# Rotary rows exchanged by DMA instead of a permutation matmul, first weights loaded without a wait, fewer norms with squares added on GpSimd

**Trace summary.** The page is one execution under the profiler, slowest core; times in us unless marked ns, Lnnn a source line. Parts: engine busy times, 40 slices in busy tenths (PEclk is TensorE's granted clock), DMA queues, the critical chain, the costliest instruction groups (busy, mean ns, idle before and its releaser), DMA issues.

```text
span 4092.2 us, 68050 instructions; the slowest of 8 cores (4080.4 to 4092.2 us)
## 1 busy us (share of the span) xinstructions
PE 3846.0 (94%) x23366; PEld 1926.9 (47%) x23366; DVE 2094.4 (51%) x3643; ACT 1574.8 (38%) x2521; POOL 694.1 (17%) x932
## 2 busy tenths in 40 slices
PE   4999899999999989999989999999998998999998
PEld 2555444444455544444445554444445555444443
DVE  3764354344765445443587544544347654463335
ACT  3456452112345644111345564411133555541113
POOL 1000331001300133000320013310032002320002
PEclk9999999999999999999999999999999999999998
DMA  5212603222421352322283135132234124322224
GB/s 141 45 27 42 97 7 57 37 39 46 64 45 23 55 85 60 50 42 39 42 230 45 23 58 81 16 52 39 38 52 65 30 33 70 56 40 38 39 39 119
DMA packets 137908, 225.90 MB, mean 55 GB/s; under 512 B 48496, under 2 KB 48880, under 8 KB 132976
## 3 DMA queue, kind: packets, MB, share of 16 engines
q0 software_dynamic: 94464, 172.01, 27.5%
q1 hardware_dynamic: 43120, 49.54, 4.1%
HBM read 367.77 MB, written 16.78 MB: 94 GB/s over the span
## 4 chain that ended last, share of the span: by engine, by line
PE 82%; DVE 8%; issue 4%; DMA 3%; ACT 2%; POOL 1%; DVEq 0%; SPq 0%; ACTq 0%; POOLq 0%
PE pp L248 69%; PE pp L412 4%; PE pp L390 2%; PE pp L258 2%; DMA wb<-wst 2%; PE pp L374 1%; DVE bX L927 1%; DVE tF L1028 1%; PE pp L439 1%; POOL bX L1286 1%; DVE hT L927 1%; DVE bC L1037 1%; PE pp L515 1%; DMA outT<-hT 1%; DVE U L1019 1%
## 5 line engine op out<-in xcount | busy, mean ns | idle before, releaser
L248 PE MATMUL pp<-bX,wb 128*128 128x512 bf16 x6656 | 1495.9, 380 | 48.9 <-DVE bC L1037 46.3
L248 PEld LDWEIGHTS pp<-bX,wb 128*128 128x128 bf16 x6656 | 638.8, 98 | 844.7 <-issue 110.1
L248 PE MATMUL pp<-bA,wb 128*128 128x512 bf16 x4608 | 1031.3, 382 | 2.2 <-DVE bC L1037 1.9
L972 DVE TENSOR_TENSOR hT<-pp,hT 128x512 f32<-128x512 f32 x768 | 523.3, 690 | 821.0 <-PE pp L248 820.3
L1266 POOL DMA_DIRECT2D wb<-wst x656 | 349.2, 533 | 3035.5 <-PE pp L248 2603.9
L875 ACT ACTIVATE tF<-pp 128x512 f32<-128x512 f32 x512 | 305.8, 597 | 1227.2 <-PE pp L248 1191.1
L248 PEld LDWEIGHTS pp<-bA,wb 128*128 128x128 bf16 x4608 | 449.6, 98 | 561.1 <-issue 40.5
L816 ACT ACTIVATE E<-pp 128x1024 bf16<-128x1024 f32 (+3 forms) x640 | 538.4, 893 | 331.9 <-PE pp L390 168.9
L1221 DVE TENSOR_TENSOR bA<-tF 128x512 bf16<-128x512 f32 x512 | 352.7, 694 | 491.8 <-ACT tF L875 491.7
L1286 POOL TENSOR_TENSOR bX<-bX 128x512 f32<-128x512 f32 (+1 forms) x266 | 341.9, 1299 | 316.5 <-ACT bX L616 300.4
L616 ACT ACTIVATE bX<-hT 128x512 f32<-128x512 f32 (+1 forms) x432 | 259.8, 626 | 332.3 <-DVE hT L972 293.5
(11 more groups left out here) (98 smaller groups left out, 2224.9 us busy)
## 6 DMA issues: line engine op xcount, KB each, us to landing
wb<-wst POOLq DMA_DIRECT2D x656, 256.0 KB, 3.7
hT<-xT SPq DMA_DIRECT2D x16, 1024.0 KB, 12.5
outT<-hT SPq DMA_DIRECT2D x16, 1024.0 KB, 6.0
bC<-memT SPq DMA_DIRECT2D x2, 1024.0 KB, 14.0
bV<-xT SPq DMA_DIRECT2D x1, 2048.0 KB, 7.6
bC<-xT SPq DMA_DIRECT2D x1, 2048.0 KB, 7.8
bA<-obw SPq DMA_TRANSPOSE x64, 2.4
U<-lamg SPq DMA_DIRECT2D x1, 384.0 KB, 9.9
```

The lines of the kernel that those rows point to most:

```text
L248: mm = pe.matmul(ps[bank], lhsT=w(k), rhs=src(k), start=(n == 0), stop=(n == KC - 1))
L972: dve.tensor_tensor(out=hT[:, t, ci, :], in0=ps[bank_of[key]], in1=hT[:, t, ci, :], op=ALU.add).then_inc(*E.done("res", key))
```

**Old kernel.**

| | us |
|---|---|
| lowest, median and highest of 3 runs | 4092.7, 4255.49, 4556.25 |
| the profiled execution's own time | 4093.52 |
| its span on core 3, the slowest | 4092.2 |
| TensorE matmuls busy in the span | 3846.0 (94%) |
| VectorE, ScalarE, GpSimd busy | 2094.4, 1574.8, 694.1 |
| weight queue's share of the 16 DMA engines | 27.5% |
| SyncE's queue's share | 4.1% |
| TensorE's share of the chain that ended last | 82% |

**Reference program.**

```python
xn = rms_norm(h, norm_mix_g[l])
proj = xn @ w_in[l]                       # q, k, v and three parts of a gated convolution
q = apply_partial_rotary(q, cos, sin)     # on 16 of the 64 rows of a half-head:
k = apply_partial_rotary(k, cos, sin)     #   [r1*c - r2*s, r2*c + r1*s, rest]
...
h = h + mixed @ w_mix_out[l]              # differential attention beside the convolution
h = h + cross_attention(rms_norm(h, norm_x_g[l]), memn, w_xq[l], w_xkv[l], w_xo[l])
f = rms_norm(h, norm_ffn_g[l]) @ w_ff1[l]
h = h + jnp.square(jax.nn.relu(f)) @ w_ff2[l]
```

**Patch.** The permutation matmul is gone. For each of the 128 groups SyncE issues four DMAs of 8 rows each, from the bf16 copy `Eb` to one of four buffers `swap` (they lie in `Ost`, cleared to zero once a layer). VectorE multiplies `swap` by the sine table, whose sign now holds the minus, two groups later. The copy into `Eb` waits until the four DMAs of two groups before have landed. The projection uses all 8 PSUM banks. The first six weight chunks are issued at once and no longer after the first tile of x; SyncE holds back tile 1 of x until the second chunk has landed. In `added`, the norms of 8 tiles no longer have their squares added by GpSimd (tiles 2 and 3 ahead of each second layer, tiles 0 and 1 ahead of the second sequence, tiles 0 and 1 of the first final norm). The lambdas, the memory projections between and behind attention, and the first mix chunks are put in another order, and two pairs of memory values share a bank.

```diff
             if kind == "mix":
-                return L[1] > 0 or (L[0] > 0 and t < 2)
-            return kind == "ffn" or (kind == "fin" and t < 2)
+                return L[1] > 0 and t < 2
+            return kind == "ffn" or (kind == "fin" and L == NSEQ - 1 and t < 2)
...
# TensorE
-                        group(key, lambda k: w[:, k, :], lambda k: bX[:, k, cols(t)], ("cosm", key), SIX,
+                        group(key, lambda k: w[:, k, :], lambda k: bX[:, k, cols(t)], ("cosm", key), ALL,
                               lambda k: ("xn", (nk, t, k)))
-                        if held is not None:
-                            rotate(held)
-                        held = key
...
-            def rotate(key):
-                n = rotated[0]
-                rotated[0] += 1
-                need("const", 1)
-                pe.wait_ge(*E.at("copied", key))
-                rb = take_bank(("rot", key), ("sinm", key), (6, 7))
-                pe.matmul(ps[rb], lhsT=permb[:], rhs=Eb[n % 2][:, 0:TC], start=True, stop=True).then_inc(*E.done("rot", key))
...
# ScalarE
-                        e_free[n % 2] = ("rot", key)
+                        e_free[n % 2] = ("swapped%d" % (n % 4), (key, 3))
                         copied(key, Eb[n % 2][:, 0:TC], ps[bank_of[key]])
...
# VectorE
+            def finish(n, key):
+                c8, t = key[2:]
+                dst = bA[:, c8 // 2 + 4 * (c8 % 2), cols(t)]
+                dve.wait_ge(*E.at("swapped%d" % (n % 4), (key, 3)))
+                dve.wait_ge(*E.at("cosm", key))
+                dve.tensor_tensor(out=swap[n % 4], in0=swap[n % 4], in1=ropeS[:, cols(t)], op=ALU.mult).then_inc(*E.done("sinm", key))
+                dve.wait_ge(*E.at("sinm", key))
+                dve.tensor_tensor(out=dst, in0=dst, in1=swap[n % 4], op=ALU.add).then_inc(*E.done("rope", key))
...
                         dve.tensor_tensor(out=dst, in0=ps[bank_of[key]], in1=ropeC[:, cols(t)], op=ALU.mult).then_inc(*E.done("cosm", key))
-                        dve.wait_ge(*E.at("rot", key))
-                        if n % 2 in last_rope:
-                            dve.wait_ge(*E.at("rope", last_rope[n % 2]))
-                        last_rope[n % 2] = key
-                        dve.tensor_tensor(out=e1, in0=ps[bank_of["rot", key]], in1=ropeS[:, cols(t)], op=ALU.mult).then_inc(*E.done("sinm", key))
-                        dve.wait_ge(*E.at("sinm", key))
-                        dve.tensor_tensor(out=dst, in0=dst, in1=e1, op=ALU.add).then_inc(*E.done("rope", key))
+                        held.append((n, key))
+                        if len(held) > 2:
+                            finish(*held.pop(0))
...
# GpSimd, start
-            pool.wait_ge(*E.at("x_in0_0", 0))
             for g in range(NSLOT):
                 load(g)
...
# SyncE
+            sp.wait_ge(*E.at("w_in1", 1))
             x_in(0, 1)
+            rope_in(0)
             x_in(0, 2)
-            rope_in(0)
             x_in(0, 3)
...
+            def swap_rows(key, n):
+
+                L, c8, t = key[1:]
+                sp.wait_ge(*E.at("copied", key))
+                if n >= 4:
+                    sp.wait_ge(*E.at("rope", swapped[n - 4]))
+                for i, (to, frm) in enumerate(((0, 8), (8, 0), (64, 72), (72, 64))):
+                    sp.dma_start(out=swap[n % 4][to:to + 8, :], in_=Eb[n % 2][frm:frm + 8, 0:TC]).then_inc(*E.landed("swapped%d" % (n % 4), (key, i)))
...
             for s, l in layers():
                 L = (s, l)
+                sp.wait_ge(*E.at("swap_zero", L))
+                for tiles in (LO, HI):
+                    for c8 in range(8):
+                        for t in tiles:
+                            key = ("qk", L, c8, t)
+                            swap_rows(key, len(swapped))
+                            swapped.append(key)
                 for qc, hh in BLOCKS:
                     sp.wait_ge(*E.at("obw", (L, qc, hh)))
```

More of the change, by code:

```diff
@@ L30 @@
 C_GMIX, C_GX, C_GFFN, C_GFIN, C_GMEM, C_CONVW, C_INVF, C_INVFLO = 0, 16, 32, 48, 56, 64, 88, 91
[L31 removed]
+C_IDENT, C_MASK, NCONST = 96, 224, 352
 LAMG = 4 * 64 + 128
@@ L101, in program @@
                  "cst_in", "lamg_in", "cmat_in", "mem_in", "pos_in", "rope_in", "turned", "next_in"]
+        names += ["swapped%d" % i for i in range(4)]
         names += ["w_in%d" % i for i in range(NSLOT)]
@@ L127, in program @@
         neglam = sb("neglam", [128, DEPTH], F32)
-        lams = sb("lams", [128, 4], F32)
+        lams = sb("lams", [128, 8], F32)
         Ost = sb("Ost", [128, 1024], F32)
@@ L145, in program @@
         angi = tF[3].bitcast(I32)[:, 384:512]
-        rope_packed = [Eb[1][:, i * 128:(i + 1) * 128] for i in range(2)]
+        rope_packed = [Eb[1][:, i * 128:(i + 1) * 128] for i in range(3)]
+        swap = [Ost.bitcast(BF16)[:, i * TC:(i + 1) * TC] for i in range(4)]
         WK = bV[:, 0:KC * 1024].rearrange("p (i c) -> p i c", i=KC)
@@ L208, in take_bank @@
                 return bank
-            ALL, SIX, FILL = tuple(range(8)), tuple(range(6)), (7,)
+            ALL, FILL = tuple(range(8)), (7,)
             def need(name, key):
@@ L320, in evac @@
             def evac(what, c8):
-                return "copied" if what == "xk" or c8 >= 6 else "moved"
+                if what == "xk":
+                    return "copied", (what, L_of[0], c8)
+                return "moved", (what, L_of[0], c8 - c8 % 2 if c8 < 4 else c8)
             def project_mem(L, what, c8, ring):
@@ L326, in project_mem @@
                 key = (what, L, c8)
-                bank = take_bank(key, (evac(what, c8), key), ring)
+                L_of[0] = L
+                c0 = 0
+                if what == "xv" and c8 in (1, 3):
+                    bank, c0 = bank_of[what, L, c8 - 1], MEM
+                else:
+                    bank = take_bank(key, evac(what, c8), ring)
                 for k in range(KC):
                     need("xn", (("mem", L[0]), 0, k))
-                    mm = pe.matmul(ps[bank][:, 0:MEM], lhsT=w[:, k, :], rhs=memn[:, k * MEM:(k + 1) * MEM],
+                    mm = pe.matmul(ps[bank][:, c0:c0 + MEM], lhsT=w[:, k, :], rhs=memn[:, k * MEM:(k + 1) * MEM],
                                    start=(k == 0), stop=(k == KC - 1))
@@ L356, in between @@
                         yield
-                for c8 in range(2):
+                for c8 in (0, 2):
                     project_mem(L, "xv", c8, FILL)
+                    project_mem(L, "xv", c8 + 1, FILL)
                     yield
@@ L362, in between @@
                     yield
-                for c8 in range(2, 6):
+                for c8 in range(4, 8):
                     project_mem(L, "xv", c8, FILL)
@@ L371, in scores @@
                 if STEPS[2 * m][2] >= 4 * STEPS[2 * m][0]:
+                    need("const", 1)
                     for n in (2 * m, 2 * m + 1):
@@ L418, in pe_program @@
             touched = set()
+            L_of = [None]
             def x_scores(L, t, extra, behind=None):
@@ L473, in extra_lo @@
                     elif what:
-                        ssq(what[1], what[2], SIX)
+                        ssq(what[1], what[2], ALL)
                 project(L, nk, LO, extra_lo)
@@ L525, in mix @@
                     chunk_end[g] = ("mm", key)
-                project_mem(L, "xv", 6, ALL)
-                project_mem(L, "xv", 7, ALL)
-                for c8 in range(5):
+                tag = lambda ci: ("mix", L, HI, ci)
+                for c8 in (0, 1):
                     project_mem(L, "xk", c8, ALL)
-                held = [take_chunk(L, W_MIX + ci, ("mix", L, HI, ci)) for ci in range(3)]
+                held = [take_chunk(L, W_MIX + ci, tag(ci)) for ci in (0, 1)]
+                mix(held[0], 0, 2)
+                mix(held[1], 1, 2)
+                for c8 in (2, 3):
+                    project_mem(L, "xk", c8, ALL)
+                held.append(take_chunk(L, W_MIX + 2, tag(2)))
+                mix(held[2], 2, 2)
+                project_mem(L, "xk", 4, ALL)
                 for ci in range(3):
-                    mix(held[ci], ci, 2)
+                    mix(held[ci], ci, 3)
                 for c8 in range(5, 8):
                     project_mem(L, "xk", c8, ALL)
-                for ci in range(3):
-                    mix(held[ci], ci, 3)
                 for ci in range(3, KC):
@@ L652, in sines @@
             def sines(s):
-                for i in range(2):
-                    act.wait_ge(*E.at("angle", (s, i)))
+                for i in range(3):
+                    act.wait_ge(*E.at("angle", (s, i % 2)))
                     if i == 0 and e_free[1] is not None:
                         act.wait_ge(*E.at(*e_free[1]))
-                    act.activation(out=rope_packed[i], in_=angf[1 + i], func=AF.Sin, scale=float(2 * np.pi)).then_inc(*E.done("sin", (s, i)))
+                    act.activation(out=rope_packed[i], in_=angf[1 + i % 2], func=AF.Sin,
```

(87 more changed lines are left out.)

20 lines of the change are left out of this document (8 added, 12 removed).

**Forecast.** TensorE was taken to set the pace before, and one copy buffer's round after, at 2.4 us a group. The terms +59 +16 +15 +13 -13 -17 -10 -6 gave +57 us on 4093, so 4150 us, range 4055 to 4280.

**After the run.** Run time went up by 3.1%.

| | before | after |
|---|---|---|
| executions compared, us | 4092.7, 4105.02 | 4233.85, 4220.06 |
| ratio of these, 95% interval | | 1.0313 [1.0214, 1.0411] |
| span of core 5, us | 4087.7 | 4217.9 |
| its mean granted TensorE clock | 0.985 | 0.968 |

The change makes the kernel 3% slower.

A forecast was written before the change was run, and what follows sets the result against it.

The forecast's parts named there:

- TensorE's pace and the worth of the matmul: 128 rotary groups: TensorE starts one every 1.94 us; removing the permutation matmul's 0.21 us is worth at most 27 us.
- The period of the exchange: Rotary groups: 2.0 us of issues, a buffer round of 4.8 us for two groups, 2.4 us a group; TensorE loses 59 us.
- The tail: Attention's first exponential waits for the last group's transfer and VectorE work: about 4 x 4 = 16 us lost.
- The sequence change: Between the sequences SyncE is busy until 2122.5 us and the exchanges queue behind it: about 15 us more.
- The gains elsewhere: Outside the exchange: earlier weights -13, GpSimd's waits -17, added squares +13 and the new order -6 us.
- Early weights: At the start, the first weights come about 13 of the 19.9 us earlier: -13 us.
- GpSimd's waits: The 17.6 us of waits for GpSimd mostly go: -17 us.
- the squares: Squares for the norms add 56 matmuls of about 0.23 us: +13 us.
- the order: The new order saves perhaps 6 us of the waits on weights: -6 us.
- The waits on the copy: First layer: TensorE already waited 27.1 us on the copy, of which some 10 us now hide: -10 us.
- The opposite case: Issues cost about 0.35 us, landings stay hidden, period falls to 1.73 us: -27 us, no tail loss, about 4050 us.

**Why the prediction was right in direction and too low in size.**

**The main cause.** The kernel became 3% slower (ratio 1.0313 [1.0214, 1.0411]) because SyncE could not issue the exchanges as fast as TensorE makes the groups. Each of the 128 groups needs four issues of 0.624 us, 2.8 us with the gaps, where TensorE takes 1.73 us for the matmuls and took 1.94 with the permutation matmul. With the permutation matmul put back alone, core 5's span fell from 4217.9 to 4042.5 us and the kernel took 4051.07 us, below the kernel before (4089.1 in that session). With twice the copy buffers it stayed at 4188.75, and SyncE did not wait once within the projection of either second layer. With twice the copy buffers and one set of four issues for two groups, of twice the bytes each, TensorE ran at 1.73 us a group in the second layer, and the span was 4095.5.

The Trainium skill, "Perfetto Trace Analysis", section "Optimizing DMA Performance", names this case: a kernel can be bound by the issuing engine's sequencer, whose track is then solid with DMA slices. This trace agrees: in the second layer 128 issues of 0.624 us fill 80 of SyncE's 97.44 us, and 80 of 90.35 with twice the buffers. The share of SyncE's queue in the 16 DMA engines was 4.3% over core 5's span all the while, so the engines that move the data show nothing of it. The Trainium skill, "DMA: Bandwidth & Descriptors", section "Rules for kernel authors", advises to coalesce many small transfers. The kernel with one set of issues for two groups agrees, with 92 us less span than the one with the same four buffers and a set for each group.

**The sum.** The prediction added up to 57 us over before: 80 for the exchange (pace, tails, sequence change, less the waits it would hide) and -23 for the rest. On core 5 it was 130 us: 175 for the exchange, measured against the kernel with the matmul put back, and -45 for the rest. Of the 175, about 128 are pace and tails, 30 the sequence change, and 17 lie outside the four projections.

**TensorE's pace and the worth of the matmul.** The prediction said that TensorE sets the pace at 1.94 us a group and that the matmul is worth 0.21 of it, at most 27 us. That step held: with one set of issues for two groups, a group took 1.73 us.

**The period of the exchange: the mis-sized term, and the step that failed.** It was put at 2.4 us a group, 59 us in all. Measured were 3.05 us in the second layer (97.44 / 32). Two steps of the estimate failed. The issues were put at 0.50 us each, 2.0 for four, although the similar issues read from the trace had taken 0.53 to 0.66; they took 0.624, and 0.667 with the gap behind each. And half the round of one copy buffer was taken for the period, as if nothing else could limit it. The round itself came out nearly as predicted: 0.6 us for the copy, 0.1, 2.6 for the issues and a median of 1.55 from the last issue's end to the copy that waited give 4.9 us, against 4.8. But SyncE serves both buffers, so four issues a group are a floor of its own that no buffers hide: 2.82 us with four buffers. Single landings of up to 3.7 us add the rest. At the measured 3.05 the same term is 128 x 1.11 = 142 us.

**The tail: mis-sized, and no separate loss here.** It was put at 4 us a layer, for the last group's transfer and vector work, on top of the pace. But TensorE runs ahead by as many groups as it has banks: eight copies were still to come when the last matmul of the projection ended, and the first exponential waits for all of them. Between the first score and the first weighted matmul 22.0 us passed in the second layer, against 4.3 before and 2.7 with the matmul put back. These 19 us are part of the loss of pace and do not add to it: 32 x 1.11 = 35.5 us, and the whole stretch was 36.1 us longer than with the matmul back. The tail shows by itself only where TensorE keeps its own pace. With one set of issues for two groups, and no gap in the matmuls, there were still 12.1 us. The 6.7 us a layer that the removed matmuls save (32 x 0.21) go into this longer tail, and the stretch took 85.2 us against 85.8 with the matmul. That is why the exchange gains nothing even when issues are cheap enough.

**The sequence change: half the size, and a landing left out.** SyncE's late start was put at 15 us. In the first layer of the second sequence TensorE waited 37.0 us in one piece, from 2135.2 to 2172.2 us, and the stretch was 65.7 us longer than with the matmul back, against 36.1 and 33.4 in the second layers: about 30 us for the change. SyncE did start late, at 2149.49 us. But 22.7 of the 37.0 us came after that. The prediction counted about 2.2 us from the issues until the last exchange has landed, and this one took 18.3 us from the end of its issue, until 0.6 us after the last tile of x, which SyncE had issued ahead of it. Moving these exchanges to ScalarE's queue, in the kernel with one set of issues for two groups, shortened the stretch by 21.6 us.

**The gains elsewhere: too low.** Early weights, GpSimd's waits, the squares and the order were put at -13, -17, +13 and -6, -23 us together. The kernel with the matmul put back was 45 us shorter on core 5. The start came as said: the first value matmul at 25.3 us in place of 37.9. Between attention and the next projection, and after the last attention, 29 us were gained; how they divide among the norms and the new order was not measured. The order's own term did not come from weights: with the matmul put back TensorE still waited 37.9 us for them behind attention (26.4 and 11.5), where before it was 31.3 and 9.5.

**The waits on the copy.** The prediction let 10 of the 27.1 us that TensorE had waited on the copy in the first layer hide behind the exchange. The 27.1 us are the sum over all four layers; 15.9 of them lie in the first layer of the first sequence. No run shows the term by itself: with the matmul put back, and no exchange, these waits fell from 29.0 to 16.1 us on core 5.

**The clock: missing.** The prediction had no term for TensorE's clock. In the stretch of the second layer the mean granted clock was 0.86 of the full 2.4 GHz with the exchange and 1.00 without. After 3.85 us of idling, 40 matmuls took 11.38 us, where at full clock 40 x 0.216 = 8.6 were due; in the first 5.25 us of them the granted clock was 0.50, which is 1.2 GHz.

**The opposite case** was named as issues of 0.35 us with the landings hidden. One set of issues for two groups came nearest to it (0.31 us for each of the four exchanges of a group) and reached the 1.73 us, but not the shorter tail it also assumed, and so landed at the time of before and not 40 us below.

**What to carry to other kernels.**

Price a small DMA three times: its issues as a share of the issuing engine's time per step, the round of the buffers it holds, and what stands ahead of it in the same queue, for its start and for its landing. Four issues in a step that lasts 1.7 us are too many at 0.624 us each, however few bytes they move; merge them over several steps. When work is taken off the busiest engine and put into a chain beside it, look at where that engine next needs the end of the chain: its lead over the chain comes back as a wait there.

**What the runs showed of the hardware.**

An issue on SyncE between buffers on the chip took 0.624 us at the median, with 8 KB and with 16 KB alike, and 0.04 us passed to the next. In the second layer of the kernel after, the copies that waited for an exchange started 1.35 to 3.7 us after the end of its last issue, 1.55 us at the median. Right behind seven loads of 1 MB in the same queue, with the DMA engines' busy share at 1.00, it was 18.4 us; from ScalarE's queue, beside such loads, at most 7.4 us.
